# Both memory value blocks of the second layer in the norm ahead of its first FFN, and six split places from there on

## What was changed

Value block 3 of the second layer moves, in the order of the blocks, in front of the second layer's first FFN, and its product and the copy of its result move from `norm(1, 0)` to `norm(0, 2)`. As `mem` is then no longer read, `LAST` is chosen as the first place that fits from the start of that FFN on, in place of the last one in the projections of the mixing: it goes from split block 260 (the first query block, `("q", 1, 0)`) to split block 190 (`("g", 2, 2)`).

```diff
@@ BLOCKS
         if _f == 0:
-            BLOCKS += [(("mem", _l, _i), 8) for _i in (range(4) if _l == 0 else [3])]
+            BLOCKS += [(("mem", _l, _i), 8) for _i in (range(4) if _l == 0 else [])]
         elif _l < L - 1:
-            BLOCKS += [(("mem", _l + 1, 2), 8)]
+            BLOCKS += [(("mem", _l + 1, _i), 8) for _i in (2, 3)]
...
-LAST = max(s for s in range(NO[AT["k", L - 1]], NO[AT["gate", L - 1, 0]] + 1)
+LAST = min(s for s in range(NO[AT["g", 2 * L - 2, 0]], NO[AT["gate", L - 1, 0]] + 1)
            if s % NH == 0 and (NO[AT["gate", L - 1, 0]] - s) % 2 == 0)
@@ ScalarE, norm
                 if which == 0:
-                    prep_after(AT["mem", l, 0 if l == 0 else 3])
-                for late in {(0, 0): [(0, 2), (0, 3)], (0, 1): [(1, 0), (1, 1)], (0, 2): [(1, 2)], (1, 0): [(1, 3)]}[l, which]:
+                    prep_after(AT[("mem", 0, 0) if l == 0 else ("d", 2 * l, KC - 1, 2)])
+                for late in {(0, 0): [(0, 2), (0, 3)], (0, 1): [(1, 0), (1, 1)], (0, 2): [(1, 2), (1, 3)], (1, 0): []}[l, which]:
                     take_mem(*late)
@@ VectorE, norm
-                prep_after(AT[("mem", l, 0 if l == 0 else 3) if which == 0 else ...])
+                prep_after(AT[(("mem", 0, 0) if l == 0 else ("d", 2 * l, KC - 1, 2)) if which == 0 else ...])
@@ TensorE, norm
-                for block in {(0, 0): [(0, 1), (0, 2), (0, 3)], (0, 1): [(1, 1)], (0, 2): [(1, 2)], (1, 0): [(1, 3)]}[l, which]:
+                for block in {(0, 0): [(0, 1), (0, 2), (0, 3)], (0, 1): [(1, 1)], (0, 2): [(1, 2), (1, 3)], (1, 0): []}[l, which]:
                     mem_block(*block)
```

More of the change, by code:

```diff
@@ L1147, in norm @@
                 rest_of_x(KC - 1)
-                prep_after(AT[("mem", l, 0 if l == 0 else 3) if which == 0 else ("wo", l, KC - 1) if which == 1 else ("d", 2 * l + 1, KC - 1, 2)])
+                prep_after(AT[(("mem", 0, 0) if l == 0 else ("d", 2 * l, KC - 1, 2)) if which == 0 else ("wo", l, KC - 1) if which == 1 else ("d", 2 * l + 1, KC - 1, 2)])
             def mix(l):
```

## The computation

```python
def _layer(x, ...):
    x = _layer_norm(ALPHA * x + 0.5 * _swiglu(x, ffn1_w_gate, ffn1_w_up, ffn1_w_down), ln1_g, ln1_b)
    h = x @ w_in                                   # pool | q | k | v | cross q | 3 gates
    ...                                            # pooling, sliding-window attention
    y_x = _cross_attention(xq.reshape(...), mem_k, mem_v)
    merged = g0 * (y_pool @ w_br_pool) + g1 * (y_swa @ w_br_swa) + g2 * (y_x @ w_br_cross)
    x = _layer_norm(ALPHA * x + merged @ w_o, ln2_g, ln2_b)
    return _layer_norm(ALPHA * x + 0.5 * _swiglu(x, ffn2_w_gate, ffn2_w_up, ffn2_w_down), ln3_g, ln3_b)

for l in range(DEPTH):                             # DEPTH = 2, D_MODEL = 1024, N_MEM = 256, X_WIDTH = 256
    mk = (mem_prompt @ w_mem_k[l]).reshape(bp, N_MEM, N_X_HEADS, HEAD_DIM)
    mv = (mem_prompt @ w_mem_v[l]).reshape(bp, N_MEM, N_X_HEADS, HEAD_DIM)
```

## Where the time went without the edit

| what | value |
|---|---|
| time, median of 3 runs | 1000.99 us |
| profiled execution, its own time | 998.13 us |
| its span, slowest core | 996.6 us |
| spans of the 8 cores | 990.7 to 996.6 us |
| PE busy | 951.6 us, 95% |
| DVE busy | 691.1 us, 69% |
| ACT busy | 549.2 us, 55% |
| chain that ended last | PE 81%, DVE 5%, issue 5%, DMA 3% |
| HBM read, mean over the span | 204 GB/s |

### Its profile

How to read it: one execution, slowest core, us unless ns; L and a number is a source line. 1 busy time by engine, 2 the same in 40 slices (tenths; PEclk the granted TensorE clock), 3 DMA queues, 4 the chain that set the end, 5 groups by cost and what they waited for, 6 DMA issues and landing times.

```text
span 996.6 us, 20295 instructions; the slowest of 8 cores (990.7 to 996.6 us)
## 1 busy us (share of the span) xinstructions
PE 951.6 (95%) x6702; PEld 921.7 (92%) x6702; DVE 691.1 (69%) x1062; ACT 549.2 (55%) x942; POOL 106.4 (11%) x136
## 2 busy tenths in 40 slices
PE   6999999999999999999999999999999899878996
PEld 5999999999998899989999999999998789768896
DVE  4544444455687677887777678777768887877886
ACT  5434343324456675556656456666655677655773
POOL 0000000012540000160000034000013600000000
PEclk9999999999999999999999999999999999989998
DMA  9965544553575448647777867777774987979993
GB/s 261 326 177 145 150 142 132 156 138 106 175 212 164 138 132 205 176 146 222 228 229 208 239 168 222 218 225 226 234 222 130 288 255 219 300 217 323 329 302 133
DMA packets 61909, 204.77 MB, mean 205 GB/s; under 512 B 9648, under 2 KB 11056, under 8 KB 61536
## 3 DMA queue, kind: packets, MB, share of 16 engines
q1 hardware_dynamic: 61808, 203.48, 69.0%
HBM read 201.78 MB, written 1.80 MB: 204 GB/s over the span
## 4 chain that ended last, share of the span: by engine, by line
PE 81%; DVE 5%; issue 5%; DMA 3%; DVEq 2%; ACT 2%; SPq 1%; ACTq 0%; POOL 0%; POOLq 0%
PE psum L1403 28%; PE psum L1393 12%; PE psum L1394 11%; PE psum L1395 11%; PE psum L1405 11%; DMA raw<-in_w 3%; DVE wl L905 2%; PE psum L1402 2%; ACT wh L556 1%; PE psum L1726 1%; PE psum L1583 1%; DVEq L909 1%; PE psum L1711 1%; PE psum L1585 1%; PE psum L1678 1%
## 5 line engine op out<-in xcount | busy, mean ns | idle before, releaser
L905 DVE TENSOR_TENSOR wl<-raw,wh 128x1024 fp32r<-128x1024 f32 (+1 forms) x370 | 445.7, 1213 | 180.3 <-ACT wh L556 175.3
L556 ACT ACTIVATE wh<-raw 128x1024 fp32r<-128x1024 f32 (+1 forms) x370 | 378.9, 1035 | 161.8 <-PE psum L1395 92.1
L1403 PE MATMUL psum<-xs,wh 128*128 128x400 f32 (+3 forms) x1040 | 310.1, 366 | 7.5 <-DVE xs L1137 4.0
L1405 PE MATMUL psum<-xs,wl 128*128 128x200 f32 (+3 forms) x910 | 230.7, 253 | 0.0
L1403 PEld LDWEIGHTS psum<-xs,wh 128*128 128x128 f32 x1040 | 189.6, 189 | 15.3 <-issue 14.7
L1405 PEld LDWEIGHTS psum<-xs,wl 128*128 128x128 f32 x910 | 174.4, 192 | 0.1
L1393 PE MATMUL psum<-xs,wh 128*128 128x326 f32 x368 | 116.2, 316 | 9.3 <-DVE xs L1358 8.4
L1394 PE MATMUL psum<-xs,wh 128*128 128x326 f32 x368 | 115.8, 315 | 0.0
L1395 PE MATMUL psum<-xs,wl 128*128 128x326 f32 x368 | 115.1, 313 | 0.0
L1403 PE MATMUL psum<-hs,wh 128*128 128x400 f32 x352 | 104.0, 366 | 0.0
L1393 PE MATMUL psum<-wh,xs 128*72 128x256 f32 x272 | 79.0, 290 | 6.7 <-DVE h_tok L1006 3.6
(11 more groups left out here) (214 smaller groups left out, 1492.6 us busy)
## 6 DMA issues: line engine op xcount, KB each, us to landing
raw<-in_w SPq DMA_DIRECT2D x346, 512.0 KB, 5.2
raw<-in_w SPq DMA_DIRECT2D x32, 384.0 KB, 4.4
cst<-in_cst SPq DMA_DIRECT2D x1, 1363.0 KB, 17.5
x<-in_x SPq DMA_DIRECT2D x4, 326.0 KB, 7.6
norm_rows<-in_rows SPq DMA_DIRECT2D x2, 576.0 KB
raw<-in_w SPq DMA_DIRECT2D x8, 128.0 KB, 7.2
mem<-in_mem SPq DMA_DIRECT2D x2, 512.0 KB, 13.9
mks<-in_mks SPq DMA_DIRECT2D x2, 256.0 KB, 3.1
```

The source lines that it names most:

```text
L556: nc.scalar.activation(wh[:, slot(b), 0:cols], raw[:, b % NR, 0:cols], ACT.Copy).then_inc(w_hi, 1)
L905: nc.vector.tensor_tensor(wl[:, slot(b), part], raw[:, b % NR, part], wh[:, slot(b), part].bitcast(F32), ALU.subtract).then_inc(w_lo, 1)
L1403: out = nc.tensor.matmul(both, w[0], v, start=first, stop=last)
L1405: out = nc.tensor.matmul(bank[b][:, 0:n], w[1], v[:, 0, :], start=False, stop=False)
```

## Timing with the edit

Run time went up by 1.2%.

The kernel became slower: the ratio to the time before is 1.0122, with a 95% interval of 1.0097 to 1.0146, some 12 us on 1001.02 us. The undisturbed executions took 1011.53 to 1015.41 us; the plain median of all, 1066.76 us, holds disturbed ones and is not used. The profiled execution took 1011.53 us, with a span of 1010.0 us on the slowest core.

A forecast was written before the change was run, and what follows sets the result against it. TensorE was taken to bound the kernel where the change acts. The terms 2.1 - 0.5 - 0.5 + 0.3 gave +1.4 us, so 1002.4 us, range 1000.0 to 1005.0 us.

The forecast's parts named there:

- The failed step: Weight transfers for the mixing: they resume only when the FFN ends, as before, so no lead there; no time added.
- The strongest rival named: Front of the mixing: ScalarE's and VectorE's relief removes the 2.4 us wait and 1.0 us at the queries; 999.7 us.
- What the second value block costs: Norm ahead of the second layer's first FFN: after part comes back, the next FFN block starts 2.1 us later.
- the dropped copies: Front of the mixing: two mv copies on ScalarE go away, giving back about 0.5 us.
- lost to the clock: Norm ahead of the mixing: longer TensorE idling lowers its clock, mostly hidden under the key wait; adds 0.3 us.
- What the sixth place brings: Mixing: an extra ScalarE split comes forward from two in a row ahead of the query copies; gives back 0.5 us.

## Afterwards

### Why the prediction was wrong

The prediction was 1002.4 us, within 1000.0 to 1005.0 us; the kernel took 1.0122 times the time before (1.0097 to 1.0146), some 12 us more.

**The main cause.** With six split places from the start of the second layer's first FFN on, ScalarE splits six blocks ahead in place of five. It works in program order, and the split that it makes ahead of the last two squares of the norm is then that of the first cross query block. The queue that loads weights stops one block before that one, until the FFN's last product is done, because the caches that it loads next go where the FFN still reads. So ScalarE waited 12.82 us for a transfer that could start only when the FFN had ended, the squares waited behind it, and TensorE stood still for 12.57 us at the norm's sum, on the slowest core (10.1 to 14.2 us over the eight). Letting the queue issue that one block ahead of its wait, all else as changed, took the loss away (997.59 us beside 999.79 us, ratio 0.9989, 0.9969 to 1.001). Moving the queue's wait one block earlier in the kernel before brought the same loss without the change (1012.63 us, ratio 1.0129). The kernel with the value block moved but five places kept took 1000.71 us (ratio 1.0001, 0.9991 to 1.0011).

**The failed step.** The prediction said that weight transfers for the mixing resume only when the FFN ends, as before, so that the sixth place brings no lead there. The fact was right and the conclusion missed half, a term put at nothing that came to some 12 us: a place that looks further ahead also demands a block earlier, and where the transfer can't come earlier the demand turns into a wait. The silent queue was to be seen in the trace of the kernel before: no weight is issued there between 744.5 and 761.6 us.

```profile
700.08 44.37 SPq L465 DMA_DIRECT2D raw<-in_w  x22
...
761.64 37.30 SPq L465 DMA_DIRECT2D raw<-in_w  x20
```

What had to be done was to count on ScalarE: from the last split ahead of the squares, five blocks ahead is the second pool block, the last one issued before the queue stops; six ahead is the one behind it. The kernel before stood exactly at the edge. The Trainium skill, "PSUM — Partial Sum Buffer", section "Engine vs sequencer instructions", states that the queues of ScalarE, VectorE and GpSimd are "strict FIFO". By that rule a split that lacks its block holds the norm's squares behind it, and the trace agrees: the squares start at 771.41 us, right behind the split of 770.44.

**The strongest rival named.** It was a gain from less work on ScalarE and VectorE; no way that led far above the range was considered, and the range had no room for a new dependency.

**What the second value block costs.** The prediction took 2.1 us, since the first two FFN blocks had lasted from 601.6 to 607.0 us. The row at 607.07 was misread as their end. It is the last chunk of the first block; the last chunk of the second, in the same kernel before, is this:

```profile
607.44 0.26 PE L1402 MATMUL psum<-xs,wl 128*128 128x200 f32 x1
```

In the kernel after, the second L1402 starts at 609.27 us. Counted from the norm's first product, L1604 (594.69 before, 595.50 after), it comes 1.0 us later, not 2.1. The stretch from that product to the same one of the next norm is 1.1 us longer on the median core. The misread row explains some 0.4 us of the difference. Another 0.4 us is the block's own price: it was taken as 3.81 us once more, but the two blocks together hold TensorE from 597.62 us only to 604.76 us, 7.1 us. The last 0.2 us lie in the two FFN blocks, forecast at 4.7 us. The term was right in kind and twice too large.

**What comes back at the front of the mixing.** Forecast were 0.5 us from the dropped copies, and 0.3 us lost to the clock under the 2.4 us wait. With the value block moved alone, the wait for the rotated keys fell from 2.40 to 0.87 us, the clock was 0.50 for part of the projections, and the end of that wait came 0.5 us later, counted from the norm. With the queue's wait one block later and six places, it came at the same distance, 15.6 us. The gain of 0.2 us that the two terms gave together did not show there in either run; over the whole of norm and mixing, the value block moved alone changed nothing that could be told (92.3 beside 92.2 us).

**What the sixth place brings.** Forecast were 0.5 us. Behind the wait for the rotated keys, up to the merge, the cores at an undisturbed clock took 76.1 to 76.2 us before, 76.1 to 76.3 us with the value block moved alone and 74.1 to 74.2 us in the changed kernel: the sixth place brings some 2.0 us, four times the forecast. The changed kernel has this gain too; the stall outweighs it, and norm and mixing grew from 92.2 to 102.8 us on the median core.

**The clock in the stall.** The granted clock was 0.50, the lower level of 1.2 GHz, from some 2.5 us into TensorE's stall until 783.8 us, 3 us after it had begun on the projections. The norm's product of the squares, two records in the trace, took 1.01 us in place of 0.58. From L1604 to the end of the wait for the rotated keys the kernel after takes 28.5 us and the kernel before 15.6 us; 12.3 us of the 12.9 us of difference are the longer wait for the squares, and at most the other 0.6 us the clock. The Trainium skill, "TensorE: Matmul & The Clock Gate", section "Part 1: The HAM clock gate (the "warmup" mystery)", states that the array runs at 1.2 GHz when idle and at 2.4 GHz when busy; the trace agrees, with product times of 0.67 and 0.42 us at the two levels.

### What to carry to other kernels

When the number of blocks prepared ahead grows, walk the in-order engine that prepares them and name the block it wants at each place where it also serves a norm, then look up whether the loading queue has issued that block by then (here it had not, and ScalarE waited 12.82 us); a queue that stops for a buffer is a hard edge, and one block past it cost 12 us here. A gap in the queue's timeline of the kernel before (17 us without a weight issued) marks such an edge. With one place more and the queue's wait one block later, the deeper lookahead cost nothing here, and the mixing became some 2.0 us shorter; the whole kernel was not faster by more than its interval (ratio 0.9969 to 1.001), and more than one block was not run.

### What the runs showed of the hardware

The fall of TensorE's clock did not follow the length of the idle time alone. In the kernel before, all eight cores wait 2.39 to 2.40 us for the first rotated keys. On cores 0, 1, 2 and 7 the granted clock stayed at 1.00 for the next 6 us at least; on cores 3, 4, 5 and 6 it fell to 0.50 within 1 to 2 us of the end of the wait. In the changed kernel with the queue's wait one block later, the slowest core waited 2.07 us at the same place, until 774.49 us, and the lower level followed (window, length, busy time of PE, PEld, DVE, ACT and POOL, PEclk, DMA share, GB/s):

```profile
774.00:776.00 2.00, 1.51 (x12) 1.54 (x13) 1.35 (x3) 1.74 (x3) 2.00 (x4) 0.96 0.98 303
776.00:778.00 2.00, 2.00 (x9) 2.00 (x9) 0.39 (x1) 0.59 (x2) 1.72 (x3) 0.50 0.99 313
```

On core 1 of that run the wait there was 1.17 us and the clock was 1.00 from 775 us on. One such fall cost some 0.8 us: in the kernel before, from the end of the wait to the merge took 76.1 to 76.2 us on the four cores without it and 76.9 to 77.4 us on the four with it. An estimate of what idle time costs through the clock has to allow for either case.
